# Norm sums of a delta-rule output: one float32 product with ones against two rounded products

**Profile.** The page is one execution under the profiler, slowest core; times in us unless marked ns, Lnnn a source line. Parts: engine busy times, 40 slices in busy tenths (PEclk is TensorE's granted clock), DMA queues, the critical chain, the costliest instruction groups (busy, mean ns, idle before and its releaser), DMA issues.

```text
span 3159.7 us, 39638 instructions
## 1 busy us (share of the span) xinstructions
PE 3127.2 (99%) x16862; PEld 2565.6 (81%) x16862; DVE 1660.9 (53%) x2255; ACT 1361.8 (43%) x1755; POOL 187.7 (6%) x222
## 2 busy tenths in 40 slices
PE   9999999999999999999999999999999999999999
PEld 7888887888788888888888788788888886788767
DVE  5443348854544433444337856554434558564684
ACT  5222338654432223222236754432223657554673
POOL 0000001300000000000000210000000004100050
PEclk9999999999999999999999999999999999999999
DMA  4222221132122223222221113122223221132202
GB/s 175 100 89 92 100 80 67 42 107 94 57 104 94 85 100 107 96 94 91 96 94 67 54 55 123 64 93 94 95 91 111 80 94 41 62 105 89 85 30 85
DMA packets 49519, 275.05 MB, mean 87 GB/s; under 512 B 5312, under 2 KB 8896, under 8 KB 26304
## 3 DMA queue, kind: packets, MB, share of 16 engines
q1 hardware_dynamic: 49344, 272.53, 24.7%
HBM read 270.41 MB, written 2.10 MB: 86 GB/s over the span
## 4 chain that ended last, share of the span: by engine, by line
PE 92%; DVE 5%; ACT 2%; issue 1%; DMA 0%; SPq 0%; POOL 0%; DVEq 0%; ACTq 0%; POOLq 0%
PE banks L348 81%; PE banks L1669 1%; PE banks L2598 1%; PE banks L2639 1%; ACT weights L2979 1%; DVE weights L3027 1%; PE banks L1827 1%; PE banks L1705 1%; PE banks L1684 1%; PE banks L1654 0%; PE banks L1840 0%; DVE weights_turned L3048 0%; PE banks L3294 0%; PE banks L466 0%; DVE slab_lo L323 0%
## 5 line engine op out<-in xcount | busy, mean ns | idle before, releaser
L348 PE MATMUL banks<-x_hi,slab_hi 128*128 128x512 f32 x2560 | 1006.2, 393 | 2.6 <-DVE x_lo L435 1.5
L348 PE MATMUL banks<-x_hi,slab_lo 128*128 128x512 f32 x2560 | 996.7, 389 | 0.0
L348 PE MATMUL banks<-x_lo,slab_hi 128*128 128x512 f32 x2560 | 996.4, 389 | 0.0
L316 ACT ACTIVATE slab_hi<-slab_raw 128x2048 fp32r<-128x2048 f32 (+2 forms) x274 | 479.7, 1751 | 890.1 <-PE banks L348 888.5
L323 DVE TENSOR_TENSOR slab_lo<-slab_raw,slab_hi 128x2048 fp32r<-128x2048 f32 (+2 forms) x270 | 563.5, 2087 | 412.8 <-ACT slab_hi L316 412.6
L348 PEld LDWEIGHTS banks<-x_hi,slab_hi 128*128 128x128 f32 x2560 | 480.5, 188 | 111.0 <-issue 8.9
L348 PEld LDWEIGHTS banks<-x_lo,slab_hi 128*128 128x128 f32 x2560 | 480.6, 188 | 101.4 <-issue 2.9
L348 PEld LDWEIGHTS banks<-x_hi,slab_lo 128*128 128x128 f32 x2560 | 480.5, 188 | 100.9
L348 PE MATMUL banks<-hidden_hi,slab_hi 128*128 128x512 f32 x704 | 273.9, 389 | 0.0
L348 PE MATMUL banks<-hidden_lo,slab_hi 128*128 128x512 f32 x704 | 273.9, 389 | 0.0
L348 PE MATMUL banks<-hidden_hi,slab_lo 128*128 128x512 f32 x704 | 273.9, 389 | 0.0
(11 more groups left out here) (402 smaller groups left out, 4086.1 us busy)
## 6 DMA issues: line engine op xcount, KB each, us to landing
slab_raw<-slabs SPq DMA_DIRECT2D x195, 1024.0 KB, 4.8
slab_raw<-slabs SPq DMA_DIRECT2D x64, 704.0 KB, 4.1
slab_raw<-slabs SPq DMA_DIRECT2D x16, 640.0 KB, 3.9
h<-xT SPq DMA_DIRECT2D x8, 256.0 KB, 5.7
memory<-memT SPq DMA_DIRECT2D x2, 1024.0 KB, 6.1
out<-h SPq DMA_DIRECT2D x7, 256.0 KB, 4.9
constants<-con SPq DMA_DIRECT2D x1, 1412.5 KB, 10.3
slab_raw<-slabs SPq DMA_DIRECT2D x4, 256.0 KB, 4.8
```

The source lines that it names most:

```text
L316: self.nc.scalar.activation(self.wh[:, g % self.HIGHS, 0:w], self.raw[:, g % self.RAWS, 0:w], ACT.Copy).then_inc(self.hi_ready, 1)
L348: mm = self.nc.tensor.matmul(out, left[a], right[c], start=start and n == 0, stop=stop and n == 2)
```

**Timings so far.**

- median of three executions: 3160.0 us
- the profiled execution: its time, its span: 3161.43 us, 3159.7 us
- PE busy: 3127.2 us, 99% of the span, x16862
- DVE busy: 1660.9 us, 53%
- ACT busy: 1361.8 us, 43%
- POOL busy: 187.7 us, 6%, x222
- PE's share of the chain that ended last: 92%, of it line 348 81%
- granted PE clock: 0.998

**Task.**

```python
def hybrid_mixer(xn, w_in, conv_w, a_log, dt_bias, sb_out_norm, gdn_out_norm, w_out):
    ...
    sb = stick_breaking_attention(sq, sk, sv)
    sb = rms_norm(sb, sb_out_norm.reshape(SB_HEADS, 1, SB_HEAD_DIM))
    ...
    go = gated_delta_rule(gq, gk, gv.astype(F32), g, beta)
    go = go.transpose(0, 2, 1, 3)
    go = rms_norm(go, gdn_out_norm) * jax.nn.silu(gdn_z...)
    ...
    return jnp.concatenate([sb, go], axis=-1) @ w_out
```

**Change tried.** The five squares tiles of a layer are each split on GpSimd into a rounded part (`sq_hi`, float32r) and the remainder (`sq_lo`, `last_lo`). TensorE waits for the split and makes two float32r products of each, where it made one float32 product. The matrix is the rounded matrix of minus ones that the mixer has already made (so the scale of the log changes its sign), and for the last tile a rounded copy of `heads64`, which ScalarE makes beside the other two at the start of the mixer. The new tiles lie in memory that is free at the time.

```diff
+        self.both_heads = k.at("sb_both_heads", [P, P], k.sumsq_at + 1024, F32R)
...
-        self.signs = signal("sb_signs", 2)
+        self.signs = signal("sb_signs", 3)
...
-                pe.wait_ge(*self.signs.at(2))
+                pe.wait_ge(*self.signs.at(3))
...
-        for to, of in ((self.tail, "neg_tail"), (self.full, "neg_ones")):
+        for to, of in ((self.tail, "neg_tail"), (self.full, "neg_ones"), (self.both_heads, "heads64")):
             nc.scalar.activation(to[:], k.c(of), ACT.Copy).then_inc(self.signs.sem, 1)
...
+        self.sq_hi = k.scratch("gdn_squares_hi", [P, 5, S], 74624, F32R)
+        self.sq_lo = k.scratch("gdn_squares_lo", [P, 4, S], 66432, F32R)
+        self.last_lo = k.scratch("sb_squares_lo", [P, S], 78720 + 5 * 2048, F32R)
+        self.sq_rounded, self.sq_split = Signal(k, "gn_rounded", 5), Signal(k, "gn_split", 5)
...
-                nc.scalar.activation(self.squares[:, c, :], k.ps[:, 4 + c, :], ACT.Ln, scale=1.0 / GD_DIM, bias=EPS) \
+                nc.scalar.activation(self.squares[:, c, :], k.ps[:, 4 + c, :], ACT.Ln, scale=-1.0 / GD_DIM, bias=EPS) \
...
+    def gpsimd(self, pool):
+        nc = self.k.nc
+        for c in range(5):
+            whole = self.squares[:, c, :] if c < 4 else self.last_sq
+            lo = self.sq_lo[:, c, :] if c < 4 else self.last_lo[:]
+            pool.wait_ge(*self.squared.at(c + 1))
+            nc.gpsimd.tensor_copy(self.sq_hi[:, c, :], whole).then_inc(self.sq_rounded.sem, 1)
+            pool.wait_ge(*self.sq_rounded.at(c + 1))
+            nc.gpsimd.tensor_tensor(lo, whole, self.sq_hi[:, c, :].bitcast(F32), ALU.subtract) \
+              .then_inc(self.sq_split.sem, 1)
+
     def tensor(self, pe, s):
+        nc = self.k.nc
         if s == 1:
             for c in range(4):
-                pe.wait_ge(*self.squared.at(c + 1))
-                self.k.nc.tensor.matmul(self.k.ps[:, 4 + c, :], self.k.ones[:], self.squares[:, c, :],
-                                        start=True, stop=True).then_inc(self.summed.sem, 1)
+                pe.wait_ge(*self.sq_split.at(c + 1))
+                nc.tensor.matmul(self.k.ps[:, 4 + c, :], self.mixer.full[:], self.sq_hi[:, c, :], start=True, stop=False)
+                nc.tensor.matmul(self.k.ps[:, 4 + c, :], self.mixer.full[:], self.sq_lo[:, c, :], start=False, stop=True) \
+                  .then_inc(self.summed.sem, 1)
         elif s == 2:
-            pe.wait_ge(*self.squared.at(5))
+            pe.wait_ge(*self.sq_split.at(5))
             pe.wait_ge(*self.logged.at(1))
-            self.k.nc.tensor.matmul(self.k.ps[:, 4, :], self.k.c("heads64"), self.last_sq, start=True, stop=True) \
-                .then_inc(self.summed.sem, 1)
+            nc.tensor.matmul(self.k.ps[:, 4, :], self.mixer.both_heads[:], self.sq_hi[:, 4, :], start=True, stop=False)
+            nc.tensor.matmul(self.k.ps[:, 4, :], self.mixer.both_heads[:], self.last_lo[:], start=False, stop=True) \
+              .then_inc(self.summed.sem, 1)
```

**Outcome.** Change in run time: +0.49%.

The changed kernel takes 3175.46 us (median of six executions, 3174.57 to 3182.77), the kernel before 3161.92 us beside it: ratio 1.0049, 95% interval [1.0038, 1.0059], slower by 13.5 us. The profiled execution took 3175.27 us, its span is 3173.5 us against 3159.7.

What follows compares the result with a forecast made beforehand. The prediction took TensorE to bound the kernel, without a gap through the norm. Its terms, 2 x 3.7 us lost less 2 x 0.43 us kept, gave +6.5 us and a forecast of 3166.5 us, range 3162.5 to 3171.

Steps and rivals of the forecast that it cites:

- the sum of +6.5 us: Norm, both layers: 3.7 us lost at the four sums less 0.43 us kept at the fifth, per layer.
- TensorE waits for GpSimd's splits: Norm sums: TensorE comes 2.6 us after the first square and finishes the last pair about 671.8 instead of 668.07.
- The rate of GpSimd, 0.84 us for the rounding and 2.3 us a tile: Norm splits: copy about 0.84 us, subtraction 1.28 us and two handoffs of 0.1 us each make 2.3 us per tile.
- the 9.2 us of the sum: Norm, four tiles split at 2.3 us each, from the first square near 662.0 to the fourth split near 671.3.
- GpSimd and VectorE slowing each other: Norm, while VectorE splits a slab: if the two slow each other, the total may be +10 us instead of +6.5.
- A wait costs its own length: Norm sums: TensorE's delay was counted as 3.7 us lost in each layer, with no term for the clock.
- Two rounded products save 0.43 us a sum: Norm sums: two float32r products cost 0.42 us against 0.86 us for one float32 sum, 0.43 us less each.
- whatever TensorE loses or saves there goes straight into the time: Norm: TensorE works through it without a gap, so its losses and savings there change the kernel's time directly.
- 3.7 was forecast: Norm, first four sums: TensorE through at about 671.8 instead of 668.07, 3.7 us lost, the same in layer two.
- the fifth sum, whose saving was kept: Norm, last tile: its split ends near 673.6, before TensorE has worked through the following slab, keeping 0.43 us a layer.
- the 4.3 us of the ten cheaper sums: Norm, both layers: 0.43 us less a sum gives 4.3 us over ten sums if every operand were there in time.

**Why the prediction had the direction right and the size wrong.**

The prediction was 3166.5 us, range 3162.5 to 3171, slower likeliest. The kernel took 3175.46 us. The main cause is the forecast one: TensorE reaches the sums before GpSimd has split the squares, and it waits there 11.9 us in the two layers, where it had waited for nothing. Two costs that enlarge the loss were not in the sum of +6.5 us: GpSimd was held up by VectorE, and TensorE's clock fell behind the waits.

- **TensorE waits for GpSimd's splits: right.** The chain of waits runs through GpSimd from 661.15 to 672.49 us in the first layer, and the changed kernel loses 7.8 us in each layer's norm stretch, which is the part from the delta rule's scan to the cross attention.
- **The rate of GpSimd, 0.84 us for the rounding and 2.3 us a tile: wrong both ways.** Undisturbed, a rounding takes 0.61 and a tile 1.90 us. The 0.84 us was that of a copy of 64x512, not of a rounding of 128x512. Four tiles would have taken 7.6 us, less than the 9.2 us of the sum; with two of the roundings held up they took 11.4 us.
- **GpSimd and VectorE slowing each other: named as an aside at +10 us in all, and left out of the sum. This step failed.** It is what happened. Two roundings a layer start while VectorE splits a weight slab, and take 2.21 and 2.68 us. With VectorE's operation replaced by a memset, which reads nothing, the roundings took 0.61 us, TensorE's wait fell from 11.9 to 6.2 us, the norm stretches were 6.7 us shorter, and the kernel took 3170.06 us. This agrees with the Trainium skill, SBUF — State Buffer, section "Who interferes with whom", which says that a VectorE instruction with two inputs in SBUF contends with a GpSimd instruction that reads SBUF, and that the ports which the two share are an exclusive lock. A split of slabs against a rounding is such a pair, and a memset against a rounding isn't: 2.21 and 2.68 us against 0.61. The trace of before let this collision be seen: its slab split ran from 661.51 to 663.80 us, over the end of the first square near 662.0:

```profile
661.51 2.29 DVE L323 TENSOR_TENSOR slab_lo<-slab_raw,slab_hi 128x2048 fp32r<-128x2048 f32 x1 [1.68 <-ACT slab_hi L316]
```

- **A wait costs its own length: the step that failed most plainly.** The prediction has no term for the clock anywhere; it priced TensorE's delay at the clock of before. Behind waits of 0.88 and 1.17 us the granted clock fell from 1.00 to 0.50, the level of 1.2 GHz, and stayed there for about 10 us, over a further wait of 2.7 us: the last pair took 1.0 us instead of 0.47, the next slab 7.6 us instead of 5.7. With products that nobody reads put into the waits the clock stayed at 1.00 and the norm stretches were 4.5 us shorter. The whole kernel then took 3174.51 us against 3175.46, a difference within the noise; in its profiled execution the clock was low elsewhere, in the second layer's inversion and scan, and whether the added products had a part in that isn't shown. The Trainium skill, TensorE: Matmul & The Clock Gate, section "What's actually happening", has it that the slower clock is the default and activity lifts it; the trace agrees, since the clock came back, near 677.6 us, only after TensorE had worked without a gap again.
- **Two rounded products save 0.43 us a sum: right as a duration, wrong as a gain.** A pair takes 0.47 us against 0.86. But where only the fifth tile was split, so that nothing was waited for, 0.40 us was saved at the sum, 0.29 us of it was lost again where TensorE then stood before a slab that VectorE had not split yet, and nothing of it was left at the cross attention. The prediction said that whatever TensorE loses or saves there goes straight into the time. That held for the losses and not for this saving: a busy share of 99% doesn't say how far ahead the other engines are, and here they were hardly ahead.

The first layer's sum then is: the start of the slab behind the four sums moves by 6.4 us against the squares (from 6.69 to 13.08 us behind the first square's start), where 3.7 was forecast. Of the 2.7 us between them 2.2 are the longer splits (11.4 against 9.2 us) and 0.5 the slow last pair. The lower clock in that slab adds 1.9, and the fifth sum, whose saving was kept this time since TensorE was late and slabs were waiting, gives back 0.4. That is 7.9 us, against 7.8 measured over the stretch, and 15.6 in the two layers. Over both layers the forecast thus missed 4.4 us of splits and some 4.8 us of clock.

The range ended at 3171, 11 us above the kernel before. With the collision in place and the clock kept up, the norm stretches were 11.1 us longer than before, near the +10 that the prediction gave for the collision; part of that nearness is luck: the +10 added 3.5 us for both layers to a sum whose splits were 1.6 us a layer too long, while the held-up roundings cost 3.7 us a layer. The clock was in no bound of the range, and it took the time out of it.

What stays open is the 2 us between 15.6 and the 13.5 us of the medians. The fastest executions of the two kernels, 3158.74 and 3174.57 us, are 15.8 us apart. The granted clock is also low now and then in the inversion and scan ahead of the norm, in some executions and not in others, and in the traces this moved such a part by 1 to 4 us. Open is also whether the 4.3 us of the ten cheaper sums would arrive if all five splits were ready in time.

**What to carry to other kernels.**

Before a saturated engine's work is made shorter by an operation on another engine, find when the operand is ready and when the saturated engine comes for it, and look which VectorE operations with two inputs in SBUF run in that gap: here GpSimd stood behind two of them a layer, for 1.6 and 2.1 us. Price a wait of TensorE at its length plus the work that follows at the lower clock; here the clock added 4.5 us to 11.9 us of waits. And read what the next slab or input waits for before a saving is counted: where its supply is just in time, the saving only turns into another wait.

**What the runs showed of the hardware.**

- The collision goes both ways, and a lock fits it better than shared bandwidth. A rounding that started 1.74 us before the end of VectorE's split took 2.21 us, that is 1.74 + 0.47, and one with 2.21 us still to go took 2.68, that is 2.21 + 0.47. VectorE's split, started while GpSimd was in a subtraction for another 0.30 us, took 2.45 instead of 2.29 us; in the kernel with the sums moved later, 0.90 us of such overlap made it 3.05 us. In all four cases whoever comes second is longer by the overlap less 0.14 us, and whoever comes first isn't longer. The waiting shows as a longer record, not as idle time.
- A VectorE operation with one operand in PSUM and one in SBUF (`xa_k`, from 663.92 us) ran inside a GpSimd subtraction of the changed kernel, and both kept their usual length, 0.42 and 1.27 us.
- GpSimd's rounding of 128x512 float32 to float32r takes 0.61 us and its subtraction 1.27 us; on the chain they stand 0.07 us apart, so a handoff of GpSimd to itself is cheap here.
- The clock fell although TensorE's single waits were short: in the kernel without the collision none was over 1.2 us, and the clock was 0.50 from 670 to 674 us all the same. The length of one wait doesn't settle it either: in the kernel with the splits and the sums moved later, a wait of 1.85 us before the output projection left the clock at 1.00 in layer one (705 to 715 us) and was followed by a fall to 0.66 in layer two (1925 to 1930 us).
